# Normalising the even heads' probabilities of the first attention on GpSimd instead of VectorE

## The chip, the core and the metric

The kernel runs on one core of a Trainium2 chip. Its engines each work through a queue of their own, in order: TensorE (PE in the profile, PEld for its weight loads), VectorE (DVE), ScalarE (ACT), GpSimd (POOL) and SyncE (SP), which issues the DMAs. They meet at semaphores. The metric is the device time of one execution in microseconds, as the median of several runs.

## What is computed

Two transformer blocks in a row, in float32, on 1024 tokens of width 1024. The change lies in the first block's attention, which the reference writes so (shortened; 8 heads of 64, a sliding window of 128 on blocks of 128, ALiBi bias, and a sink logit in the denominator):

```python
scores = jnp.einsum('bnqhgd,bnkhd->bnhgqk', q, kb).astype(jnp.float32) * (HEAD_DIM ** -0.5)
scores = jnp.where(valid[None, :, None, None], scores + bias, NEG_INF)
probs = jax.nn.softmax(jnp.concatenate([scores, sink], axis=-1), axis=-1)[..., :-1]
out = jnp.einsum('bnhgqk,bnkhd->bnqhgd', probs.astype(v.dtype), vb)
```

Around it stand a norm, one input projection (`h @ w_in`, six outputs), a pooling mixer, gates and an output projection; the second block, which takes most of the time, has two more attentions and a feed-forward network.

## The kernel before

All products of weights and activations are made of three TensorE passes on split operands: a high part and a low part of each (`Hh`, `Hl` for activations, `Wh`, `Wl` for weights). ScalarE casts the high part of a weight (L2793), and VectorE or GpSimd subtracts it for the low part (L2187, L2903). Such a dense product of 128 rows is 24 matmuls of 512 columns into one of three PSUM banks `D` (L1092).

**The first attention** goes through 32 row steps, `ROWS1`: four pairs of heads `qt`, and eight blocks `b` of 128 queries each. One step handles an even and an odd head side by side, with 256 keys (128 for `b` = 0). A step goes through these stages, each on the engine named:

1. TensorE makes the scores `S` of both heads (L1381, L1382).
2. VectorE adds the bias, writes the logits to `SPs` and takes the row maximum, once per head (L1670), then a small step for the sink (L1676).
3. ScalarE takes the exponentials in place, with their sum (L2520), and that of the sink (L2524).
4. VectorE adds the sink to the sums (L1714) and takes the reciprocal (L1717).
5. The probabilities are multiplied by the reciprocal: the even head's half of `SPs` on VectorE (L1720), the odd head's on ScalarE (L2541).
6. TensorE transposes them into a bank `T` (L1411): four transposes, two for `b` = 0. It waits for both halves.
7. ScalarE casts the high part to `PTa` (L2555), VectorE makes the low part (L1742).
8. TensorE multiplies with the values into the one bank `PV` (L1442); ScalarE and VectorE add its two halves into `C` (L2577, L1764), which frees the bank for the next step.

`SPs` has four buffers, so stage 2 of a step waits for the transposes of the step four before it. Between these pieces TensorE runs the dense products of the projections that are still to come (queries, then gates and pooling), whose results VectorE and ScalarE also take out of PSUM (L1785, L1793, L2599, L1821, L1831).

**What sets the order.** Every engine's work is written as streams: generators that issue instructions and yield an estimated cost. A planner (`Pace`) reads all streams when the kernel is built, plays them forward with those costs, backward for due times, and so on for six rounds, and keeps the order that ends first by its estimate. Costs of the class `Shared` take turns at one port in that play. Each engine then issues its streams in exactly that order. So a stream that is added changes the order of everything that the planner plays beside it. The names of the streams touched are `dve_normalise`, a new `pool_normalise`, and `turned`, which waits for them.

Of the kernel before, what the change touches and what calls it, by code (L numbers as in the profile page):

```python
# [6 lines left out]
ALU = mybir.AluOpType  # L7
# [22 lines left out]
def dve2(n):  # L30
    return Shared(125 + 0.52 * n)
# [14 lines left out]
def pool(n):  # L46
    return Shared(280 + 0.9 * n)
# [217 lines left out]
def two_block_kernel(nc, xt, w1, wo1, w2, wfa, wba, wbb, wo2, wup, wdn, poolw, vec, alibi, relb,  # L265
# [13 lines left out]
    with ExitStack() as scope:  # L279
# [25 lines left out]
        sm = sb(scope, "sm", [128, 96])  # L305
# [770 lines left out]
        def tensor(e, w):  # L1076
# [325 lines left out]
            def turned():  # L1402

                for i, (qt, b) in enumerate(ROWS1):
                    x, kbs = ("t1", qt, b), (0, 1) if b else (1,)
                    w.wait_ge(*at("dve_normalise", "row", qt, b))
                    w.wait_ge(*at("act_normalise", "row", qt, b))
                    free_bank(x)
                    for kb in kbs:
                        for hh in range(2):  # L1410
                            m = e.transpose(psum[bank[x]][:, kb * 256 + hh * 128:kb * 256 + hh * 128 + 128],  # L1411
                                            SPs[:, i % 4, hh, kb * 128:kb * 128 + 128], ident)
                    m.then_inc(*raised("pe_tr", x))
                    yield 109 * 2 * len(kbs)
# [64 lines left out]
        def vector(e, w):  # L1479
# [228 lines left out]
            def normalised():  # L1708
                for i, (qt, b) in enumerate(ROWS1):
                    n = 256 if b else 128  # L1710
                    lo, base = 256 - n, 32 + 16 * (i % 4)
                    ls, es, ri = (sm[:, base + 2 * j:base + 2 * j + 2] for j in (1, 3, 4))
# [5 lines left out]
                    yield 90  # L1718
                    w.wait_ge(*at("dve_normalise", "one", qt, b))
                    e.tensor_scalar(SPs[:, i % 4, 0, lo:256], SPs[:, i % 4, 0, lo:256], ri[:, 0:1], None, ALU.mult).then_inc(  # L1720
                        *raised("dve_normalise", "row", qt, b))
                    yield dve2(n)
                for hd, j in UNITS:
# [1150 lines left out]
        def gpsimd(e, w):  # L2874
# [46 lines left out]
            def bias():  # L2921
                for hd in range(16):
# [35 lines left out]
                    if s and hd > 1:  # L2958
                        w.wait_ge(*at("pool_bias", "band", hd))
                        for x in PAIR_ON_POOL[hd // 2 + 1]:  # L2960
                            yield from weights(x, "pool_bias")

            def mixed():
                for half, n in MIXED:
# [58 lines left out]
            def squares():  # L3023
# [11 lines left out]
                for n in range(2):  # L3035
# [5 lines left out]

            return {"pool_norm": (0, 0, norms()), "pool_weights": (2, 0, lows()), "pool_bias": (1, 0, bias()), "pool_mixed": (0, 0, mixed()),
                    "pool_sums": (1, 0, differences()), "pool_wsums": (2, 0, weight_sums()),
# [425 lines left out]
```

## Time and profile before

| | |
|---|---|
| median of 3 runs | 1787.16 us (1786.97 to 1787.86) |
| the profiled execution, its own time | 1787.27 us |
| its span, first to last instruction | 1785.4 us |
| TensorE busy | 1773.9 us (99%) |
| VectorE busy | 1363.2 us (76%) |
| ScalarE busy | 870.1 us (49%) |
| GpSimd busy | 509.9 us (29%) |
| granted TensorE clock | 0.999 (of its upper level, 2.4 GHz) |

Times of instructions come from one profiled execution; its own time stands 0.11 us above the median, and 1.9 us of it lie outside the span. The row steps of the first attention run from about 60 to 167 us of the span. An engine's busy time is what its instructions cover, so two that overlap count once; the end of a matmul is modelled, and a short stop of TensorE can hide under the end of the matmul before it.

### The profile page before, as it was taken

Reading aid. Unit: us, or ns where it says so; the run is one execution under the profiler, and the core shown is the slowest. Engines: PE = TensorE matmul, PEld = TensorE weight load, DVE = VectorE, ACT = ScalarE, POOL = GpSimd, SP = SyncE. Lnnn points to the kernel's source line nnn. Section 1 sums busy time; section 2 is a strip of 40 time slices with the busy share of each in tenths; the row PEclk is TensorE's granted clock in tenths of the full one; section 3 lists DMA queues with packets and bytes.
Section 4 is the critical chain, followed back from the end, with each engine's and each line's share of the span. In section 5 each row is a group of like instructions: output and inputs, shape, how many; then the busy total and the mean of one; then the engine's idle time right before and its main releaser. Section 6 shows DMA issues by size and latency. Waiting matters only on the chain.

```text
span 1785.4 us, 25273 instructions
## 1 busy us (share of the span) xinstructions
PE 1773.9 (99%) x8825; PEld 1494.7 (84%) x8825; DVE 1363.2 (76%) x2589; ACT 870.1 (49%) x1690; POOL 509.9 (29%) x488
## 2 busy tenths in 40 slices
PE   9999999999999999999999999999999999999998
PEld 7888888877888889988888888888888888888887
DVE  7798574888554788888878897697667678777777
ACT  6697233545333577766566444352223234334334
POOL 0110010013322011132323242026666645324223
PEclk9999999999999999999999999999999999999999
DMA  5101413343333321232226427424444477546233
GB/s 215 48 25 37 147 37 106 131 137 113 113 118 103 107 79 53 77 105 80 69 69 220 137 84 242 144 98 142 159 165 154 159 280 274 182 150 228 101 130 130
DMA packets 83837, 229.71 MB, mean 129 GB/s; under 512 B 8896, under 2 KB 16384, under 8 KB 80640
## 3 DMA queue, kind: packets, MB, share of 16 engines
q1 hardware_dynamic: 83152, 227.67, 38.0%
q8 instruction: 71, 1.16, 0.3%
q14 instruction: 54, 0.44, 0.1%
q10 hardware_dynamic: 560, 0.43, 0.1%
HBM read 163.55 MB, written 55.08 MB: 122 GB/s over the span
## 4 chain that ended last, share of the span: by engine, by line
PE 93%; DVE 3%; ACT 2%; issue 1%; DMA 0%; POOL 0%; POOLq 0%; DVEq 0%; ACTq 0%
PE D L1092 55%; PE S L1092 16%; PE T L1092 7%; PE PV L1459 4%; PE T L1425 3%; PE S L1397 2%; PE S L1398 2%; PE D L1133 2%; PE S L1133 1%; DVE SPs L1670 1%; ACT SPs L2520 1%; DVE C L1764 0%; PE D L1116 0%; PE D L1181 0%; PE PV L1299 0%
## 5 line engine op out<-in xcount | busy, mean ns | idle before, releaser
L2793 ACT CAST Wh<-Wr 128x1024 fp32r<-128x1024 f32 (+2 forms) x188 | 151.1, 804 | 261.5 <-PE D L1092 183.9
L1092 PE MATMUL D<-Hh,Wh 128*128 128x512 f32 x1000 | 263.0, 394 | 0.4 <-DVE xe L2148 0.3
L1092 PE MATMUL D<-Hh,Wl 128*128 128x512 f32 x1000 | 263.0, 393 | 0.0
L1092 PE MATMUL D<-Hl,Wh 128*128 128x512 f32 x1000 | 262.7, 393 | 0.0
L1092 PEld LDWEIGHTS D<-Hh,Wh 128*128 128x128 f32 x1000 | 183.3, 188 | 36.2 <-DVE xe L2148 0.8
L1092 PEld LDWEIGHTS D<-Hh,Wl 128*128 128x128 f32 x1000 | 184.0, 188 | 35.2
L1092 PEld LDWEIGHTS D<-Hl,Wh 128*128 128x128 f32 x1000 | 184.0, 188 | 35.2
L2187 DVE TENSOR_TENSOR Wl<-Wr,Wh 128x1024 fp32r<-128x1024 f32 (+2 forms) x175 | 176.2, 1007 | 42.1 <-ACT Wh L2793 41.5
L2793 ACT CAST Wh<-Sx 128x512 fp32r<-128x512 f32 (+1 forms) x120 | 70.5, 592 | 148.9 <-PE D L1092 81.1
L2187 DVE TENSOR_TENSOR Wl<-Sx,Wh 128x512 fp32r<-128x512 f32 (+1 forms) x120 | 106.9, 898 | 22.0 <-ACT Wh L2793 21.4
L2532 ACT ACTIVATE SP<-SP,sm 128x640 f32<-128x640 f32 (+7 forms) x128 | 94.5, 739 | 52.6 <-DVE sm L1703 51.2
L2990 POOL TENSOR_TENSOR xe<-xe 128x512 f32<-128x512 f32 x56 | 82.8, 1491 | 103.3 <-DVE xe L2077 102.2
L1092 PE MATMUL D<-T,Wh 128*128 128x512 f32 (+1 forms) x456 | 109.9, 382 | 0.0
L2935 POOL TENSOR_SCALAR SP<-nb,cq 128x128 f32<-128x128 f32 (+3 forms) x64 | 51.2, 799 | 176.3 <-PE T L1425 141.9
L1753 DVE TENSOR_TENSOR PTb<-T,PTb 128x512 fp32r<-128x512 f32 (+1 forms) x152 | 90.5, 613 | 13.2 <-ACT PTb L2565 12.0
L1092 PEld LDWEIGHTS D<-T,Wh 128*128 128x128 f32 x456 | 83.6, 188 | 16.8 <-DVE xe L2148 0.4
L2565 ACT CAST PTb<-T 128x512 fp32r<-128x512 f32 (+1 forms) x152 | 76.6, 530 | 40.5 <-PE T L1425 34.5
L1459 PEld LDWEIGHTS PV<-PTb,V 128*128 128x128 f32 x608 | 85.0, 189 | 6.6 <-DVE os L1774 0.5
L1459 PE MATMUL PV<-PTb,V 128*128 128x256 f32 (+1 forms) x608 | 87.5, 278 | 0.0
L1092 PE MATMUL S<-T,Wh 128*128 128x512 f32 (+1 forms) x364 | 86.9, 380 | 0.0
L2148 DVE TENSOR_TENSOR xe<-D,xe 128x512 f32<-128x512 f32 (+1 forms) x76 | 49.3, 655 | 40.5 <-PE D L1092 40.4
L1092 PEld LDWEIGHTS S<-T,Wh 128*128 128x128 f32 x364 | 66.5, 188 | 13.0
(405 smaller groups left out, 3807.8 us busy)
## 6 DMA issues: line engine op xcount, KB each, us to landing
Wr<-w SPq DMA_DIRECT2D x62, 512.0 KB, 3.5
f_scratch<-xe SPq DMA_DIRECT2D x28, 768.0 KB, 5.1
Wr<-wdn SPq DMA_DIRECT2D x34, 512.0 KB, 4.2
Wr<-wo SPq DMA_DIRECT2D x32, 512.0 KB, 3.4
Wr<-wup SPq DMA_DIRECT2D x27, 512.0 KB, 3.9
T<-f_scratch SPq DMA_DIRECT2D x11, 1024.0 KB, 6.1
Hl<-f_scratch SPq DMA_DIRECT2D x10, 1024.0 KB, 5.7
K<-K SPq DMA_DIRECT2D x32, 256.0 KB, 3.3
```

The source lines that it names most:

```text
L1092: m = e.matmul(into, (low if n == 2 else high)(k), (operand_low if n == 1 else operand_high)(k), start=begin and (n, k) == todo[0], stop=( ...
L1133: m = e.matmul(psum[bank[x]][:, :], W[:, j * 128:j * 128 + 128], X[:, half, j, :], start=(j + n == 0), stop=(j == 7 and n == 2))
L1425: m = e.transpose(psum[bank[x]][:, o + i * 128:o + i * 128 + 128], SP[:, SP_AT[hd, 2 * j + q], c0:c0 + 128], ident)
L1459: m = e.matmul(PV[:, qs[0] * 128:qs[-1] * 128 + 128], V2[pr % 2][:, hh, kb, :], P[:, part, o:o + 128 * len(qs)], start=(g + i + part == 0) ...
L1753: e.tensor_tensor(P[:, 1, 0:n], psum[bank[x]][:, 0:n], P[:, 0, 0:n].bitcast(F32), ALU.subtract).then_inc(*raised("dve_pt", *x))
L2148: e.tensor_tensor(xk, psum[bank[x]][:, 0:cs.stop - cs.start], xk, ALU.add).then_inc(*raised("dve_evac", x, half, n))
L2187: e.tensor_tensor(low, src, high.bitcast(F32), ALU.subtract).then_inc(*raised("dve_weights", x))
L2532: e.activation(buf, buf, ACT.Exp, bias=sm[:, base + c:base + c + 1], scale=-1.0, accum_out=sm[:, base + 2:base + 3]).then_inc(*raised("act ...
L2565: e.copy(PTb[:, PT_AT[x], 0, 0:n], psum[bank[x]][:, 0:n]).then_inc(*raised("act_pt", *x))
L2793: e.copy(high, src).then_inc(*raised("act_weights", x))
L2935: e.tensor_scalar(buf, nb[:, s, 0:nk], 1.0, cap, ALU.mult, ALU.add).then_inc(*raised("pool_bias", "biased", hd, qb))
L2990: e.tensor_tensor(xe[:, g % 2, o, :], xe[:, g % 2, a, :], xe[:, g % 2, b, :], ALU.subtract).then_inc(*raised("pool_sums", label, i))
```

## The change

Stage 5 of a row step moves the even head's half from VectorE to GpSimd. The multiplication leaves `dve_normalise`, which keeps the sum and the reciprocal. A new stream `pool_normalise` waits for the reciprocal and makes the same multiplication in place, 28 times on 128 x 256 and 4 times on 128 x 128 elements. The transposes wait for `pool_normalise` and for ScalarE's half. The cost that the planner is given for one changes from `dve2(n)` to `pool(n)`, both of the class `Shared`; for 256 elements it is about twice the old one.

```diff
@@ turned() (TensorE)
-                    w.wait_ge(*at("dve_normalise", "row", qt, b))
+                    w.wait_ge(*at("pool_normalise", qt, b))
                     w.wait_ge(*at("act_normalise", "row", qt, b))
@@ normalised() (VectorE)
                     e.reciprocal(ri, ls).then_inc(*raised("dve_normalise", "one", qt, b))
                     yield 90
-                    w.wait_ge(*at("dve_normalise", "one", qt, b))
-                    e.tensor_scalar(SPs[:, i % 4, 0, lo:256], SPs[:, i % 4, 0, lo:256], ri[:, 0:1], None, ALU.mult).then_inc(
-                        *raised("dve_normalise", "row", qt, b))
-                    yield dve2(n)
@@ gpsimd()
+            def normalised():
+
+                for i, (qt, b) in enumerate(ROWS1):
+                    n = 256 if b else 128
+                    lo, ri = 256 - n, sm[:, 40 + 16 * (i % 4):41 + 16 * (i % 4)]
+                    row = SPs[:, i % 4, 0, lo:256]
+                    w.wait_ge(*at("dve_normalise", "one", qt, b))
+                    e.tensor_scalar(row, row, ri, None, ALU.mult).then_inc(*raised("pool_normalise", qt, b))
+                    yield pool(n)
...
-            return {"pool_norm": (0, 0, norms()), "pool_weights": (2, 0, lows()), "pool_bias": (1, 0, bias()), "pool_mixed": (0, 0, mixed()),
+            return {"pool_norm": (0, 0, norms()), "pool_normalise": (0, 0, normalised()), "pool_weights": (2, 0, lows()), "pool_bias": (1, 0, bias()), "pool_mixed": (0, 0, mixed()),
```

What the planner makes of it, place by place. SyncE's order of DMAs is the same row for row, and on the other engines the order is the same ahead of the first attention and behind it. Within it all four compute engines are rearranged.

On GpSimd, across the whole first attention, there stood before only the low parts of five weights (`Wl`, four pieces each) between the norm ahead of it and the low parts of `C` behind it:

```order
L2882 TENSOR_TENSOR rs_t<-sm,vt 128x4
L2892 TENSOR_TENSOR rs_t<-ms_t,sm 128x4 x2
L2903 TENSOR_TENSOR Wl<-Wr,Wh 128x256 x20
L2915 TENSOR_TENSOR Hl<-C,Hh 128x512 x6
L2892 TENSOR_TENSOR rs_t<-ms_t,sm 128x4 x3
```

Now the first part of that stretch reads (the line numbers are those of the changed kernel; L2965 is the new multiplication):

```order
L2898 TENSOR_TENSOR Wl<-Wr,Wh 128x256 x8
L2965 TENSOR_SCALAR SPs<-SPs,sm 128x128
L2965 TENSOR_SCALAR SPs<-SPs,sm 128x256 x4
L2898 TENSOR_TENSOR Wl<-Wr,Wh 128x256
L2965 TENSOR_SCALAR SPs<-SPs,sm 128x256
L2898 TENSOR_TENSOR Wl<-Wr,Wh 128x256
L2965 TENSOR_SCALAR SPs<-SPs,sm 128x256
L2898 TENSOR_TENSOR Wl<-Wr,Wh 128x256
L2965 TENSOR_SCALAR SPs<-SPs,sm 128x256
L2898 TENSOR_TENSOR Wl<-Wr,Wh 128x256
L2965 TENSOR_SCALAR SPs<-SPs,sm 128x128
```

The third weight's four pieces now stand between the row steps 4 to 8 (counted from 0). The fourth weight's pieces stand in one block between steps 11 and 12, and the fifth's between steps 21 and 22.

On TensorE, before, the transposes of step 12 were followed by one pair of scores and the values of step 10, and then by dense matmuls again:

```order
L1411 MATMUL T<-cst,SPs 128x128 x4
L1381 MATMUL S<-Ks,QQs 128x256
L1382 MATMUL S<-Ks,QQs 128x256
L1381 MATMUL S<-Ks,QQs 128x256
L1382 MATMUL S<-Ks,QQs 128x256
L1442 MATMUL PV<-PTa,Vs 128x256 x4
L1092 MATMUL D<-Hh,Wh 128x512 x8
```

Now, at the same count of dense matmuls, the transposes of steps 12 and 13 are followed by the values of step 11, and by more of the attention, up to step 15's transposes and one more pair of scores, before the next dense matmul:

```order
L1411 MATMUL T<-cst,SPs 128x128 x8
L1442 MATMUL PV<-PTa,Vs 128x256 x4
L1381 MATMUL S<-Ks,QQs 128x256
L1382 MATMUL S<-Ks,QQs 128x256
L1381 MATMUL S<-Ks,QQs 128x256
L1382 MATMUL S<-Ks,QQs 128x256
L1411 MATMUL T<-cst,SPs 128x128 x4
L1381 MATMUL S<-Ks,QQs 128x256
L1382 MATMUL S<-Ks,QQs 128x256
L1381 MATMUL S<-Ks,QQs 128x256
L1382 MATMUL S<-Ks,QQs 128x256
L1442 MATMUL PV<-PTa,Vs 128x256 x4
```

Over the whole attention, its last product with the values now has 12 dense matmuls fewer ahead of it: 496 of 512 columns in place of 508, counted from the start of the kernel. They stand behind it instead; TensorE's work as a whole is the same.

## Rows read from the trace of the kernel before

**Rows 1.** The page: busy time, and the TensorE clock by slices.
```profile
PE 1773.9 (99%) x8825; PEld 1494.7 (84%) x8825; DVE 1363.2 (76%) x2589; ACT 870.1 (49%) x1690; POOL 509.9 (29%) x488
...
PEclk9999999999999999999999999999999999999999
```
**Rows 2.** Windows: start:end, length, busy us of each engine (instructions), granted clock, DMA.
```profile
core 0: us, PE busy (x) PEld busy (x) DVE busy (x) ACT busy (x) POOL busy (x), PEclk, DMA share, GB/s
60.00:167.00 107.00, 105.83 (x623) 89.95 (x622) 100.58 (x379) 94.43 (x301) 8.64 (x12) 1.00 0.09 31
167.00:300.00 133.00, 133.00 (x594) 110.31 (x593) 82.33 (x124) 43.55 (x69) 9.95 (x6) 1.00 0.28 93
300.00:600.00 300.00, 300.00 (x1361) 245.34 (x1360) 195.16 (x286) 134.18 (x223) 64.25 (x54) 1.00 0.35 119
...
200.00:250.00 50.00, 50.00 (x222) 41.39 (x221) 31.07 (x50) 9.71 (x13) 0.00 (x0) 1.00 0.13 43
```
**Rows 3.** Waits of 60 to 167 us: who for whom, us, times, longest.
```profile
PEld PV L1442 <- issue: 3.5, 9, 0.6
...
PEld S L1381 <- DVE sm L1670: 1.2, 3, 0.4
...
PEld T L1411 <- DVE SPs L1720: 0.7, 2, 0.4
...
PE PV L1442 <- DVE C L1764: 0.6, 3, 0.2
...
PEld PV L1442 <- DVE C L1764: 0.3, 1, 0.3
```
**Rows 4.** The tile SPs: duration of each kind, ns min/median/max.
```profile
L2541 ACT ACTIVATE SPs<-SPs,sm x32: 388/510/518, 64.0 to 164.9; 128x256 f32<-128x256 f32 x28, 128x128 f32<-128x128 f32 x4
L1720 DVE TENSOR_SCALAR SPs<-SPs,sm x32: 280/346/589, 64.9 to 165.4; 128x256 f32<-128x256 f32 x28, 128x128 f32<-128x128 f32 x4
```
**Rows 5.** Timeline of VectorE: start us, us, instruction, idle before in brackets.
```profile
87.09 0.34 DVE L1720 TENSOR_SCALAR SPs<-SPs,sm 128x256 f32<-128x256 f32 x1
87.35 0.48 DVE L1670 CUSTOM_DVE_ANT_0 SPs<-S,alb,sm 128x256 f32<-128x256 f32 x1
...
91.25 0.28 DVE L1720 TENSOR_SCALAR SPs<-SPs,sm 128x128 f32<-128x128 f32 x1
91.45 0.15 DVE L1714 TENSOR_TENSOR sm<-sm 128x2 f32<-128x2 f32 x1
...
124.64 0.17 DVE L1717 RECIPROCAL sm<-sm 128x2 f32<-128x2 f32 x1
...
128.23 0.35 DVE L1720 TENSOR_SCALAR SPs<-SPs,sm 128x256 f32<-128x256 f32 x1
```
**Rows 6.** Timeline of GpSimd, here and in the second block's attention.
```profile
76.88 2.93 POOL L2903 TENSOR_TENSOR Wl<-Wr,Wh 128x256 fp32r<-128x256 f32 x4 [17.02 <-ACT Wh L2793]
...
765.02 1.43 POOL L2935 TENSOR_SCALAR SP<-nb,cq 128x256 f32<-128x256 f32 x1
...
786.66 0.37 POOL L2935 TENSOR_SCALAR SP<-nb,cq 128x128 f32<-128x128 f32 x1 [5.59 <-PE T L1425]
...
787.46 0.48 POOL L2935 TENSOR_SCALAR SP<-nb,cq 128x256 f32<-128x256 f32 x1
```
**Rows 7.** Timeline of VectorE, while GpSimd runs a weight's low part.
```profile
78.43 0.70 DVE L1714 TENSOR_TENSOR sm<-sm 128x2 f32<-128x2 f32 x1
...
79.37 0.59 DVE L1720 TENSOR_SCALAR SPs<-SPs,sm 128x256 f32<-128x256 f32 x1
...
96.14 0.68 DVE L1676 TENSOR_TENSOR sm<-sm,vc 128x2 f32<-128x2 f32 x1
...
122.24 0.41 DVE L1714 TENSOR_TENSOR sm<-sm 128x2 f32<-128x2 f32 x1
```
**Rows 8.** The page's groups: a dense matmul, busy us and mean ns.
```profile
L1092 PE MATMUL D<-Hh,Wh 128*128 128x512 f32 x1000 | 263.0, 394 | 0.4 <-DVE xe L2148 0.3
```

More of the change, by code:

```diff
@@ L1709, in normalised @@
                 for i, (qt, b) in enumerate(ROWS1):
-                    n = 256 if b else 128
-                    lo, base = 256 - n, 32 + 16 * (i % 4)
+                    base = 32 + 16 * (i % 4)
                     ls, es, ri = (sm[:, base + 2 * j:base + 2 * j + 2] for j in (1, 3, 4))
```

## The prediction

> **What bounds the kernel now.** I began with the busy times and the clock. TensorE is busy for 99% of the span at the full granted clock in every slice [rows 1], so a change on other engines can win only where TensorE stands still, or lose by making it stand. Next I read the stretch in which the change lies, 60 to 167 us, beside those behind it [rows 2]. TensorE is busy for 105.83 of its 107 us there: 1.17 us of it are idle. VectorE is busy for 100.58 us (94%), ScalarE for 94.43 (88%), GpSimd for 8.64. From 167 to 600 us TensorE shows no idle time at all. Two things follow. VectorE and ScalarE are nearly full in this stretch, but TensorE is fuller, since it fills the gaps of the attention with dense matmuls. And what TensorE gains or loses up to 167 us is passed on to the end, since the stretches behind it are bound by TensorE too and SyncE's order of DMAs is unchanged.
>
> The 1.17 us are not quite all. In a stretch of dense work 222 matmuls fill 50 us, 225 ns each [rows 2], while a dense one lasts 394 ns in the records [rows 8]. So a stop of up to 394 - 225 = 169 ns after such a matmul doesn't show. The waits of TensorE and of its weight loads that carry weight are 18 in number, 3.5 + 1.2 + 0.7 + 0.6 + 0.3 = 6.3 us [rows 3], part of which lies under running matmuls. Eighteen hidden pieces of at most 169 ns make 3.0 us, and with the visible 1.17 the ceiling on any gain here is 4.2 us. What is put down to VectorE alone is 1.2 (scores, whose bank is not yet read), 0.7 (transposes, which wait for the very instruction that is moved), 0.6 and 0.3 (values, whose bank is not yet emptied): 2.8 us.
>
> **What the change removes.** 32 multiplications leave VectorE. They last 346 ns in the median [rows 4], but VectorE overlaps the end of one instruction with the next: the next starts 0.26 us after a multiplication of 256 elements (87.35 - 87.09) and 0.20 us after one of 128 (91.45 - 91.25) [rows 5]. So 28 x 0.26 + 4 x 0.20 = 8.1 us of VectorE's queue. None of it lies on TensorE's path by itself; what it does is delay what stands behind it.
>
> It also shortens the way from the reciprocal to the transposes where VectorE's queue was long: in one step the reciprocal ended at 124.81 and the multiplication began at 128.23, 3.4 us later [rows 5], because of other work ahead of it.
>
> **What it adds.** 32 multiplications on GpSimd. The same operation, with its scalar read from a column, stands in the second block's attention: 0.48 us for 256 elements and 0.37 for 128, and once 1.43 [rows 6]. I take 28 x 0.48 + 4 x 0.37 = 14.9 us of GpSimd, which has 107 - 8.6 = 98 us free. ScalarE's half of the same step takes 0.51 us [rows 4] and starts from the same reciprocal, so with a free GpSimd the pair is ready when ScalarE's half is: the longer duration (0.48 in place of 0.35) is hidden under that. If that cover goes, because ScalarE starts earlier than GpSimd, the transposes come later by GpSimd's lag alone.
>
> Queued behind the new wait on GpSimd are the low parts of three weights, 2.93 us each [rows 6]; their dense products come later by several steps, so I cost their delay at nothing. The other way round, a step's multiplication may stand behind one piece of a weight (a quarter of 2.93, 0.73 us) or, at steps 12 and 22, behind four.
>
> **What the two engines do to each other.** Small VectorE instructions that normally last 0.15 us [rows 5] last 0.70, 0.68 and 0.41 while GpSimd runs a weight's low part, and one multiplication 0.59 in place of 0.35 [rows 7]. That is 0.55 + 0.53 + 0.26 + 0.24 = 1.6 us lost in 8.64 us of GpSimd work [rows 2], 0.18 us for each. At that rate 14.9 us more cost VectorE 2.7 us; as the moved multiplications are themselves a third of the 96 instructions that can be held so (32 each of sum, sink and multiplication), two thirds of it, 1.8 us, is the other bound. I take 2.0. The Trainium skill speaks against the change here: its page "Perfetto Trace Analysis", section "Optimizing Scalar/DVE Operations", says that moving operations between GpSimd and VectorE might not help, since they share a port of SBUF that is locked for a whole instruction. The rows above agree that there is such a loss, but at 0.18 us per us; by the rule at its strongest the 8.1 us would come back in full, which is the last rival below.
>
> So VectorE's load falls by 8.1 - 2.0 = 6.1 us, from 100.6 to 94.5 us of the stretch.
>
> **The order.** The planner puts 12 dense matmuls, 12 x 0.225 = 2.7 us, behind the attention instead of into it. TensorE's work is the same, but the attention has that much less cover. At the one place that front.md shows, four groups of transposes, three of values and three pairs of scores come with no dense matmul between them. I don't cost this at nothing: between 0 and 2.7 us, and take 0.2, since VectorE's own saving up to there, a third of 6.1 us, is about as large as the cover that is lost.
>
> **The sum**, against the profiled execution: the transposes' waits for the moved instruction go (-0.7); of the 2.1 us of scores and values that wait in VectorE's queue half goes (-1.05), as its load falls but stays near 88%; new waits of transposes for GpSimd behind a weight's piece come to about one of 0.73 us, less the slack that most steps have (+0.4); the order +0.2. Together -1.15 us: 1787.27 - 1.15 = 1786.1. The profiled execution stands 0.11 above the median of the runs, so I say 1786.0 for a median.
>
> **The rivals.**
>
> *Nothing moves.* The remaining waits go round the one bank of the values (ScalarE's copy, VectorE's addition), which the change doesn't touch, and TensorE's dense work still decides. For it: nine of the waits, 3.5 us, have no releaser that VectorE's multiplication could be [rows 3]. Against it: the 0.7 us that name it. 1787.2 us, within half a microsecond.
>
> *All of VectorE's waits go*, 2.8 us: 1784.4; with the whole ceiling of 4.2, 1783.0. For it: VectorE's queue is what all named waits wait for. Against it: VectorE stays near 88% busy and in order, and ScalarE at 88% has to be passed by every step too.
>
> *Too little cover.* The packed places make TensorE wait for the chain exponential, reciprocal, multiplication, transpose, cast, low part, which has the same number of stages as before. Price: the 12 matmuls that no longer cover, 2.7 us, with nothing gained: 1787.2 + 2.7 = 1789.9. It decides if the steps arrive no closer together than before.
>
> *The lock eats the saving*, slower. Each of the 64 small VectorE instructions of the stretch (sum and sink) meets a GpSimd multiplication and waits for half of it, 0.24 us: 15.4 us, against 8.1 saved. VectorE then needs 100.6 + 7.3 = 107.9 us in a stretch of 107 us, of which its own waits took 6.4 us before; the stretch grows by up to 7.3 us, 1794.5. It decides from the point where the loss passes 8.1 us for 14.9 us of GpSimd work, 0.54 us per us, three times the rate found above; halfway it gives 1790.8. The Trainium skill's page "SBUF — State Buffer", section "Who interferes with whom", describes such a lock as exclusive, held by whichever instruction starts first. That GpSimd multiplies in the place named is certain from the order, so that the change doesn't do what it says is no rival here.
>
> **How the numbers follow.** A measurement of this kernel can tell about 0.2%, 3.6 us, from no change: the runs shown lie within 0.9 us of each other. Chances: the forecast 0.47, nothing 0.20, all waits go 0.10, too little cover 0.15, the lock 0.08. Only the far end of the third lies over 3.6 us below 1787.2: faster 0.04. Slower takes the upper part of the lock's range, 0.06, and the case that cover and lock come together, 0.02: 0.08. Within 0.2% is left with 0.88. The range runs from the near end of the third case, 1784.2, to a little above the fourth, 1790.0, and leaves out about 0.14.
>
> **What would show it.** The windows of the changed kernel, for the same stretch: VectorE's busy time about 6 us lower, GpSimd's 15 us higher, TensorE's idle time below 1.17 us. The waits: no transposes waiting for VectorE's multiplication, and at most one or two for GpSimd. The tile SPs: 32 multiplications on GpSimd at about 0.48 us. If many last over 0.8 us, or many of VectorE's sums and sinks last 0.4 to 0.7 us as four instructions did before [rows 7], the lock was underestimated. If TensorE's idle time sits between the transposes of steps 12 and 15, it was the cover. The forecast is wrong in kind if TensorE's idle time anywhere behind 167 us changes by over a microsecond, since I take those stretches to be untouched.

## The result, and the profile of the changed kernel

The changed kernel takes 1790.26 us (1789.41 to 1791.32, 22 runs) beside 1787.1 us of the kernel before, measured together: a ratio of 1.0017, with an interval of 1.0011 to 1.0023. It is slower by 3.2 us. That is inside the 0.2% that I had called no change, but clear of the scatter, and 0.3 us beyond the upper end of the range. The profiled execution took 1790.21 us, its span 1788.4 against 1785.4 us.

VectorE is relieved as planned. The page's busy times, then the windows of the first attention and the stretch behind it, which answer to [rows 1] and [rows 2]:

```profile
PE 1775.6 (99%) x8825; PEld 1495.4 (84%) x8825; DVE 1354.0 (76%) x2557; ACT 869.7 (49%) x1690; POOL 539.4 (30%) x520
```
```profile
60.00:167.00 107.00, 104.34 (x613) 88.25 (x612) 93.22 (x346) 93.85 (x301) 38.01 (x44) 1.00 0.09 31
167.00:300.00 133.00, 133.00 (x593) 110.22 (x592) 82.80 (x125) 44.10 (x69) 9.93 (x6) 1.00 0.27 90
300.00:600.00 300.00, 299.75 (x1356) 244.68 (x1355) 193.22 (x277) 131.26 (x216) 64.17 (x54) 1.00 0.35 121
```

VectorE's busy time falls from 100.58 to 93.22 us and GpSimd's rises from 8.64 to 38.01. But TensorE stands idle for 2.66 us where it was 1.17, and starts 613 matmuls in the stretch instead of 623. Behind it TensorE's idle time grows by 0.25 us between 300 and 600 us and hardly changes elsewhere.

The two halves of the normalisation in the view of the tile SPs (ns, min/median/max), to be read beside [rows 4]:

```profile
L2965 POOL TENSOR_SCALAR SPs<-SPs,sm x32: 603/926/1964, 63.6 to 159.0; 128x256 f32<-128x256 f32 x28, 128x128 f32<-128x128 f32 x4
L2536 ACT ACTIVATE SPs<-SPs,sm x32: 386/510/513, 63.7 to 160.3; 128x256 f32<-128x256 f32 x28, 128x128 f32<-128x128 f32 x4
```

A multiplication on GpSimd lasts 0.93 us, twice the 0.48 that I had taken from [rows 6]. The waits of 60 to 167 us (who for whom, us, times, longest):

```profile
PEld PV L1442 <- DVE C L1759: 3.0, 9, 0.5
...
PEld D L1092 <- DVE QQs L1788: 0.9, 1, 0.9
PE PV L1442 <- DVE C L1759: 0.8, 3, 0.4
PEld T L1411 <- POOL SPs L2965: 0.8, 1, 0.8
...
PE D L1092 <- DVE QQs L1788: 0.7, 1, 0.7
PE T L1411 <- DVE PTa L1737: 0.6, 1, 0.6
```

GpSimd is waited for once. The new waits are for VectorE. The longest in total is of the values' weight loads for VectorE's addition, 3.0 us where it was 0.3. Another is of a kind that [rows 3] did not have: a dense matmul (D) that waits until a bank of queries (QQs) is emptied. Where they lie shows in TensorE's timeline (start us, us, instruction, idle before and its releaser):

```profile
102.80 1.03 PE L1411 MATMUL T<-cst,SPs 128*128 128x128 f32 x8
104.03 0.73 PE L1442 MATMUL PV<-PTa,Vs 128*128 128x256 f32 x4 [0.19 <-DVE C L1759]
...
106.15 0.63 PE L1411 MATMUL T<-cst,SPs 128*128 128x128 f32 x4 [0.60 <-DVE PTa L1737]
...
107.55 0.74 PE L1442 MATMUL PV<-PTa,Vs 128*128 128x256 f32 x4 [0.29 <-DVE C L1759]
108.36 0.63 PE L1411 MATMUL T<-cst,SPs 128*128 128x128 f32 x4
109.15 0.38 PE L1381 MATMUL S<-Ks,QQs 128*128 128x256 f32 x1 [0.16 <-DVE sm L1670]
...
110.58 1.19 PE L1092 MATMUL D<-Hh,Wh 128*128 128x512 f32 x4 [0.70 <-DVE QQs L1788]
```

This is the place that the section on the change shows, from the transposes of steps 12 and 13 on: 7.8 us from their start to the next dense matmul, and 1.94 of the 2.66 us of idle time in these five stops.

The dense matmul at 110.58 starts as a bank comes free. The query pair's two banks (call them D2 and D0) are emptied by ScalarE (high part, QQs) and then VectorE (low part). ScalarE's timeline of the kernel before, the second emptying of either bank, and of the changed kernel:

```profile
98.59 0.59 ACT L2599 ACTIVATE QQs<-D 64x512 fp32r<-64x512 f32 x1
...
107.48 0.59 ACT L2599 ACTIVATE QQs<-D 64x512 fp32r<-64x512 f32 x1
```
```profile
105.08 0.59 ACT L2594 ACTIVATE QQs<-D 64x512 fp32r<-64x512 f32 x1
...
114.93 0.60 ACT L2594 ACTIVATE QQs<-D 64x512 fp32r<-64x512 f32 x1
```

In the new order both come 6.5 to 7.5 us later. VectorE's low parts of the first follow at 109.12 and end at 110.53, and the next dense matmul starts at 110.58. Until then its product has no bank, and the attention runs bare. Whether the planner left the place bare for want of a bank, or the other way round, the record doesn't show.

### The profile page after: what moved, and what is told of

It is laid out like the page before. It is cut to its first block, busy times and chain, and to the rows that moved or that the text cites. A ratio compares the mean times of both kernels' runs of the same rounds, so it can differ in the third digit from the quotient of the medians.

```text
span 1788.4 us, 25255 instructions
## 1 busy us (share of the span) xinstructions
PE 1775.6 (99%) x8825; PEld 1495.4 (84%) x8825; DVE 1354.0 (76%) x2557; ACT 869.7 (49%) x1690; POOL 539.4 (30%) x520
## 4 chain that ended last, share of the span: by engine, by line
PE 96%; DVE 2%; ACT 1%; issue 1%; DMA 0%; POOL 0%; POOLq 0%; DVEq 0%; ACTq 0%
PE D L1092 56%; PE S L1092 16%; PE T L1092 7%; PE PV L1459 4%; PE T L1425 3%; PE S L1397 2%; PE S L1398 2%; PE D L1133 2%; PE S L1133 1%; PE PV L1442 1%; PE D L1116 0%; PE D L1181 0%; PE T L1411 0%; PE PV L1299 0%; PE S L1470 0%
## 5 line engine op out<-in xcount | busy, mean ns | idle before, releaser
L1092 PE MATMUL D<-Hh,Wh 128*128 128x512 f32 x1000 | 263.1, 394 | 1.1 <-DVE QQs L1788 0.7
L1092 PE MATMUL D<-Hh,Wl 128*128 128x512 f32 x1000 | 262.8, 393 | 0.0
L1092 PE MATMUL D<-Hl,Wh 128*128 128x512 f32 x1000 | 261.6, 392 | 0.0
L1092 PEld LDWEIGHTS D<-Hl,Wh 128*128 128x128 f32 x1000 | 184.4, 188 | 35.8 <-DVE Hl L1578 0.2
L1092 PEld LDWEIGHTS D<-Hh,Wh 128*128 128x128 f32 x1000 | 183.4, 188 | 37.0 <-DVE QQs L1788 0.9
L1092 PEld LDWEIGHTS D<-Hh,Wl 128*128 128x128 f32 x1000 | 183.9, 188 | 35.1
L1092 PE MATMUL D<-T,Wh 128*128 128x512 f32 (+1 forms) x456 | 109.9, 382 | 0.0
L1092 PEld LDWEIGHTS D<-T,Wh 128*128 128x128 f32 x456 | 83.6, 188 | 16.9 <-DVE xe L2143 0.4
L1092 PE MATMUL S<-T,Wh 128*128 128x512 f32 (+1 forms) x364 | 86.9, 380 | 0.0
L3025 POOL TENSOR_TENSOR nb<-Wr 128x512 f32<-128x512 f32 (+1 forms) x26 | 32.9, 1264 | 151.7 <-DVE Wl L2182 118.6
```

Source lines behind the costliest of these rows:

```text
L1092: m = e.matmul(into, (low if n == 2 else high)(k), (operand_low if n == 1 else operand_high)(k), start=begin and (n, k) == todo[0], stop=( ...
```

## The experiments

Two theories at first. **Order**: the loss is that of the planner's new order, whichever engine multiplies. **GpSimd**: it is that of the engine, whose 0.93 us makes the pair of halves late.

**Six corners: order by engine.** The planner is made to plan for one kernel, and the instructions are issued otherwise (`book.counting` is true while the plan is made). Of the new order with the multiplication on VectorE, behind the reciprocal:

```diff
                     e.reciprocal(ri, ls).then_inc(*raised("dve_normalise", "one", qt, b))
+                    if not book.counting:
...
+                        w.wait_ge(*at("dve_normalise", "one", qt, b))
+                        e.tensor_scalar(SPs[:, i % 4, 0, lo:256], ..., ri[:, 0:1], None, ALU.mult).then_inc(*raised("pool_normalise", qt, b))
```

> Every engine's order is that of the changed kernel, but the multiplication is issued on VectorE again, right behind the reciprocal. Theory O (the new order costs the 3.1 us, through the stretch of steps 12 to 15 without dense matmuls): about 1790 us, TensorE still idle near 104 to 111 us of the span. Theory G (the multiplication on GpSimd lasts 0.93 us and is late): about 1787 us, that idle time gone.

GpSimd's own multiplication is then issued for the plan alone. Of the order before with the multiplication on GpSimd (planned as `dve_even` on VectorE, which the transposes wait for in the plan, and GpSimd's step planned at nothing):

```diff
+                    if book.counting:
+                        ...  # the old multiplication, raising dve_even, for the plan alone
+                    yield dve2(n)
...
@@ gpsimd()
-                    yield pool(n)
+                    yield 0.0
```

> TensorE, VectorE, ScalarE and SyncE keep the order of the kernel before, and the multiplication runs on GpSimd. Theory O: 1786 to 1787.5 us, TensorE's idle time in 60 to 167 us near the 1.17 of before. Theory G: 1789 to 1791 us, with transposes waiting for GpSimd.

Two more leave the even heads' multiplication out, in either order; nothing waits for it.

> The order of the kernel before, and the even half isn't multiplied at all (its probabilities stay unnormalised). The most that freeing VectorE of this work can give with that order. Theory O: 1785 to 1787 us. Theory G says the same. If it is 1787 or more, VectorE's 8.1 us were worth nothing to TensorE.

> The order of the changed kernel, and the even half isn't multiplied at all (its probabilities stay unnormalised), so no engine is late on its account. Theory O: 1789 to 1790.5 us although there is less work than in any other. Theory G: 1785 to 1787 us.

| | on VectorE | on GpSimd | left out |
|---|---|---|---|
| order before | 1787.1 (kernel before) | 1786.0, 0.9993 [0.9984, 1.0002] | 1785.9, 0.9993 [0.9984, 1.0002] |
| new order | 1796.9, 1.0053 [1.004, 1.0067] | 1790.3 (changed kernel) | 1790.6, 1.0018 [1.0009, 1.0027] |

The engine theory falls: with the multiplication left out altogether, the new order is as slow as with it on GpSimd. Its stops are the same five; here is TensorE's timeline of that run, to be laid beside the one above:

```profile
104.42 0.74 PE L1443 MATMUL PV<-PTa,Vs 128*128 128x256 f32 x4 [0.17 <-DVE C L1760]
106.54 0.63 PE L1412 MATMUL T<-cst,SPs 128*128 128x128 f32 x4 [0.60 <-DVE PTa L1738]
107.93 0.74 PE L1443 MATMUL PV<-PTa,Vs 128*128 128x256 f32 x4 [0.29 <-DVE C L1760]
109.53 0.39 PE L1381 MATMUL S<-Ks,QQs 128*128 128x256 f32 x1 [0.15 <-DVE sm L1671]
110.96 1.20 PE L1092 MATMUL D<-Hh,Wh 128*128 128x512 f32 x4 [0.70 <-DVE QQs L1789]
```

The price of the order is the step down each column: 4.3 us with the multiplication on GpSimd (1790.3 - 1786.0), 4.7 with it left out.

With the order before, GpSimd gains 1.1 us (its interval still reaches no change), and leaving the work out gains no more in the median, though each instruction on GpSimd still lasts 0.93 us. It isn't hidden altogether: the trace has three waits for it, and the attention of the run without it is 0.76 us shorter. Windows and waits of that run, order before, on GpSimd:

```profile
60.00:167.00 107.00, 105.57 (x627) 90.91 (x626) 94.25 (x347) 94.45 (x301) 39.54 (x44) 1.00 0.09 31
```
```profile
PEld T L1411 <- POOL SPs L2971: 1.3, 2, 0.9
...
PE PV L1442 <- DVE C L1765: 0.7, 2, 0.5
...
PE T L1411 <- POOL SPs L2971: 0.5, 1, 0.5
...
PEld S L1381 <- DVE sm L1670: 0.3, 1, 0.3
```

The first corner missed by far under both theories. The new order puts other work on VectorE where the multiplication used to stand; issued on VectorE all the same, TensorE waits for the values' addition for 3.6 us, and the window holds 579 matmuls:

```profile
60.00:167.00 107.00, 99.99 (x579) 82.88 (x578) 98.84 (x369) 91.78 (x294) 9.15 (x12) 1.00 0.08 25
```

**The planner told the true cost.** Would a right price give a better order? `yield pool(n)` becomes `yield Shared(280 + 2.53 * n)`, the 0.93 us measured.

> The changed kernel with the planner told 280 + 2.53 n for the multiplication (0.93 us for 256 elements as measured) in place of 280 + 0.9 n, so it makes its whole plan anew; the DMA order changes in places too. If the wrong cost led the planner to the bare stretch: 1785.5 to 1787.5. If the planner goes wrong whatever the cost: 1788 to 1792.

1792.52 us, 1.0029 [1.0018, 1.0041]: a miss. The whole plan shifts, DMAs included. The first scores start 3.3 us later (63.64 against 60.31), before any of this work, and TensorE stands idle for 2.43 us between 300 and 600 us. Inside the attention it is idle for only 1.55 us. So most of this loss lies elsewhere, and the run says little on the cause. But it marks a limit: it has 16 dense matmuls more inside than the kernel before (332 against 316 of line L1092 up to the last values), 3.6 us of work, and its attention lasts 118.19 us, 3.5 longer than the 114.73 before.

**Emptying a bank in time.** From here on the kernel is the changed one, with single steps of the finished plan moved. First bank D2 alone, its four steps on ScalarE and VectorE put back behind steps 7 to 9:

```diff
+        shifted("scalar", "act_evac", 18, "act_o", 15)
+        shifted("scalar", "act_evac", 19, "act_o", 17)
+        shifted("vector", "dve_evac", 29, "dve_o", 17)
+        shifted("vector", "dve_evac", 30, "dve_o", 19)
```

> The changed kernel, but ScalarE's and VectorE's halves of emptying the dense bank D2 (the queries of the fourth pair, QQs from D2) stand where they stood before, behind row steps 7 to 9 instead of behind steps 10 and 11. TensorE's order is that of the changed kernel. If the late emptying costs only the wait of the next dense matmul at the end of the bare stretch: about 0.7 us less than 1790.3, 1789.5. If it costs nothing: 1790.3. If VectorE's and ScalarE's order is the whole cause: 1787.

Then two dense groups of four moved into the bare place as well, the number inside the attention unchanged:

```diff
+        shifted("tensor", "pe_dense", 128, "pe_pv", 11)
+        shifted("tensor", "pe_dense", 129, "pe_qk", 19)
```

> As the run with the bank emptied early, and in addition two groups of four dense matmuls of that bank stand inside the bare stretch, one ahead of the scores behind step 11's values, one behind the next scores but one; the multiplication stays on GpSimd. If the missing cover of steps 12 to 15 is the cause: TensorE's idle time of some 2 us between 103 and 111 us mostly goes, and the time is 1787.5 to 1788.7. If it was only the attention's own chain that was late: 1789.5 to 1790.5.

1789.08 us (1.001 [1.0001, 1.0019]) and 1789.69 (1.0014 [1.0005, 1.0023]). The wait for the bank goes, the others stay or move: in the second, values wait for VectorE's addition five times, 2.0 us. Emptying D2 early gives about 1.2 us back, though its interval and that of the changed kernel overlap. Shifting dense matmuls about inside the attention gives nothing more.

**The 12 dense matmuls put back.** Three groups of four are taken from behind the last values and put in behind the transposes of step 13 and two pairs of scores, with D2 emptied early:

```diff
+        regrouped((174, 175, 176), (('pe_tr', 13), ('pe_qk', 18), ('pe_qk', 19)))
```

> As the run with the bank emptied early (new order, multiplication on GpSimd), but three groups of four dense matmuls that stood behind the attention's last product with the values stand inside it: behind the transposes of step 13 and behind two of the next three scores. Its last product has 508 dense matmuls ahead of it again, not 496. Theory L (the attention takes as long as VectorE's and ScalarE's chain needs, whatever TensorE does between; dense matmuls put into it cost nothing, those taken out cost their 225 ns each): 12 x 0.225 = 2.7 us less than 1789.1, less what the attention grows: 1786.3 to 1787.3. Theory P (single late places, such as steps 12 to 15, cost the time): as the run with dense matmuls only moved within the attention, 1789 to 1790.

1789.94 us (1788.24 to 1791.13; 1.0014 [1.0005, 1.0023]): the time that theory P gave, not theory L. The five stops are gone, but the added groups reach the next bank sooner, and D0 is still emptied late:

```profile
117.32 1.20 PE L1092 MATMUL D<-Hh,Wh 128*128 128x512 f32 x4 [2.20 <-DVE QQs L1788]
```

**The counter-test**: the order before, on GpSimd, with three dense groups moved out behind the last values, `regrouped((142, 148, 154), ...)`.

> The order of the kernel before with the multiplication on GpSimd (1786.0 us), but three groups of four dense matmuls are taken out of the attention, from between steps 16 and 23, and stand behind its last product with the values; nothing else is moved. Theory L: up to 2.7 us more, 1788.0 to 1788.7. Theory P: no bare stretch arises at one place, so 1785.8 to 1786.8.

1796.71 us, 1.005 [1.0038, 1.0063], far from both expectations: 10.7 us over the same order with the 12 inside, four times the 2.7 that they take. In this order VectorE meets the emptying of those groups at its old place, and stands there for TensorE, with the attention's additions queued behind it. The waits of 110 to 180 us:

```profile
DVE D L1786 <- PE D L1092: 7.3, 4, 3.6
PE PV L1442 <- DVE C L1765: 6.9, 7, 2.1
```

So it prices an in-order queue behind late work, not the missing cover.

**Both banks early.** D0's five steps are moved too. The first places were ahead of step 12's logits, with the 12 matmuls inside and then without,

```diff
+        shifted("scalar", "act_evac", 20, "act_o", 21)
+        shifted("scalar", "act_evac", 21, "act_pt", 12)
+        shifted("vector", "dve_evac", 31, "dve_o", 19)
+        shifted("vector", "dve_evac", 32, "dve_o", 21)
+        shifted("vector", "dve_evac", 33, "dve_pt", 12)
```

> The changed kernel with the emptying of both of the next dense banks (the query pair's D2 and then D0) moved ahead of the normalisations on ScalarE and VectorE, and three dense groups (12 matmuls) taken from behind the last PV and put in ahead of steps 14 to 19. If dense matmuls missing inside the attention, for want of an emptied bank, are the whole cause: 1786.3 to 1787.3 us, the 2.2 us wait at 117 us of the run without the second bank's emptying gone, TensorE's idle time below 1.5 us. If something else of the new order costs the time: 1788 to 1790.

> The changed kernel with both banks emptied early as above, and the dense groups left where the changed kernel has them. If it is the place of the 12 dense matmuls that costs: about 1789 us, as with the first bank alone. If the late emptying by itself costs, through the waits of TensorE: 1787 to 1787.5.

and then behind step 15's logits, again with and without:

```diff
+        shifted("scalar", "act_evac", 20, "act_exp", 52)
+        shifted("scalar", "act_evac", 21, "act_pt", 14)
+        shifted("vector", "dve_evac", 31, "dve_normalise", 29)
+        shifted("vector", "dve_evac", 32, "dve_max", 55)
+        shifted("vector", "dve_evac", 33, "dve_normalise", 33)
```

> As the run with three dense groups put back in and one bank emptied early; the second bank (D0) is now emptied about 4 us earlier, in places where VectorE and ScalarE stand idle in that run (behind step 15's logits at 109 us), and not ahead of the logits of step 12 as in the run before this one, where VectorE stood 1.6 us for ScalarE's half at 105 us. If missing cover for want of an emptied bank is the whole cause: 1786.3 to 1787.5 us, no stop of TensorE over 0.7 us between 100 and 125 us. If the new order has another cost: 1788.5 to 1790, with TensorE's stops gone or not.

> The same places of emptying both banks, with the dense groups where the changed kernel has them (12 fewer inside the attention). If the place of these 12 decides: about 2 us over the run with them inside, 1788.5 to 1789.5. If emptying the banks in time is enough: within 0.5 us of that run.

They took 1789.37 (1.0012 [1.0003, 1.002]), 1792.46 (1.0027 [1.0017, 1.0037]), 1788.37 (1.0006 [0.9997, 1.0015]) and 1791.89 us (1.0025 [1.0015, 1.0035]). None was what the missing cover alone would give: each repair made a stop of its own. VectorE's low part needs both of ScalarE's halves, and stood waiting in front of work that TensorE needed. VectorE's timeline of the third:

```profile
111.97 0.69 DVE L1788 SCALAR_TENSOR_TENSOR QQs<-D,QQs 64x512 fp32r<-64x512 f32 x1 [2.37 <-ACT QQs L2594]
```

With the low parts behind that, the changed kernel's order, D2 and D0 emptied in time, and the 12 dense matmuls first inside and then outside:

```diff
-        shifted("vector", "dve_evac", 32, "dve_max", 55)
-        shifted("vector", "dve_evac", 33, "dve_normalise", 33)
+        shifted("vector", "dve_evac", 32, "dve_normalise", 33)
+        shifted("vector", "dve_evac", 33, "dve_pt", 14)
```

> As the run before, but VectorE's two low parts from bank D0 stand 1 and 2 us later, behind the additions of the values and the reciprocal of step 16, since in the run before the first of them stood 2.4 us for ScalarE's second half (110 to 112 us) and held the values back by 1.6 us. If stops of TensorE for a late or badly placed emptying are all that is left of the loss: 1786.3 to 1787.5 us, TensorE's stops in 100 to 125 us below 0.6 us. If the new order costs something else: 1788 or more with the stops gone.

> Both banks emptied early as in the run that brought the loss to nothing, with the dense groups left where the changed kernel has them, 12 matmuls fewer inside the attention. If the two are needed together: 1789 to 1790, about as with one bank alone (1789.1), TensorE's stops at 104 to 111 us still there. If the emptying alone is the cause: 1787 to 1787.7.

**1787.18 us with them inside, 1.0 [0.9991, 1.0009]; 1790.36 with them outside, 1.0017 [1.0008, 1.0026].** Against the kernel before, the loss is gone in the first and whole in the second, which is 0.4 us above what I expected of it. Against the same work in the order before (1786.0) the first still lacks 1.2 us. In all three pairs with both banks early the 12 matmuls inside are worth as much: 3.1, 3.5 and 3.2 us. Only the last pair is clean, since in the first two the attention is also 1.4 and 1.1 us longer without them; and with D2 alone early they were worth nothing (1789.94 against 1789.08). What the last two runs share, TensorE's timeline tells: the first scores, two scores around the place, and the last group of values of the run with them inside, then of the run with them outside.

```profile
60.26 0.22 PE L1381 MATMUL S<-Ks,QQs 128*128 128x128 f32 x1
...
100.32 0.39 PE L1381 MATMUL S<-Ks,QQs 128*128 128x256 f32 x1 [0.19 <-DVE sm L1670]
...
114.66 0.39 PE L1381 MATMUL S<-Ks,QQs 128*128 128x256 f32 x1 [0.51 <-DVE sm L1670]
...
174.85 0.64 PE L1442 MATMUL PV<-PTa,Vs 128*128 128x256 f32 x4
```
```profile
60.48 0.22 PE L1381 MATMUL S<-Ks,QQs 128*128 128x128 f32 x1
...
100.55 0.39 PE L1381 MATMUL S<-Ks,QQs 128*128 128x256 f32 x1 [0.20 <-DVE sm L1670]
...
114.81 0.39 PE L1381 MATMUL S<-Ks,QQs 128*128 128x256 f32 x1 [0.63 <-DVE sm L1670]
...
175.03 0.64 PE L1442 MATMUL PV<-PTa,Vs 128*128 128x256 f32 x4
```

From the first scores to the start of the last group of values it is 114.59 and 114.55 us, and between the two scores at the place 14.34 and 14.26, with 32 dense matmuls there in the first run and 20 in the second. Twelve more inside make the attention no longer.

## The cause in one table

The runs can be read together. In the changed kernel's order the attention lasts as long as its chain through ScalarE and VectorE does, and dense matmuls inside are free as long as there is a bank and TensorE has idle time for them to fill (in the run with the planner's true cost, whose order is another, 16 more came with an attention 3.5 us longer); those left over follow behind at 0.225 us each [rows 2]. That the chain sets the length is read from what TensorE waits for, and from the last two runs. So the time against before should differ by the change of the attention's length (start of the first scores to start of the last group of values, from each trace) plus 0.225 us for each dense matmul fewer inside:

| kernel | attention, us | dense inside | worked out | measured median |
|---|---|---|---|---|
| before | 114.73 | 508 | 1787.1 | 1787.1 |
| changed | 114.54 | 496 | 1789.6 | 1790.3 |
| order before, GpSimd | 114.00 | 508 | 1786.4 | 1786.0 |
| order before, left out | 113.24 | 508 | 1785.6 | 1785.9 |
| new order, VectorE | 120.58 | 496 | 1795.7 | 1796.9 |
| new order, left out | 114.87 | 496 | 1789.9 | 1790.6 |
| D2 early | 113.85 | 496 | 1788.9 | 1789.1 |
| D2 early, two groups moved within | 114.26 | 496 | 1789.3 | 1789.7 |
| D2 early, 12 inside | 115.94 | 508 | 1788.3 | 1789.9 |
| order before, 12 outside | 122.01 | 496 | 1797.1 | 1796.7 |
| D0 ahead of step 12, 12 inside | 116.27 | 508 | 1788.6 | 1789.4 |
| D0 ahead of step 12, 12 outside | 117.67 | 496 | 1792.7 | 1792.5 |
| D0 behind step 15, 12 inside | 115.68 | 508 | 1788.1 | 1788.4 |
| D0 behind step 15, 12 outside | 116.76 | 496 | 1791.8 | 1791.9 |
| D2 and D0 early, 12 inside | 114.59 | 508 | 1787.0 | 1787.2 |
| D2 and D0 early, 12 outside | 114.55 | 496 | 1789.6 | 1790.4 |

For the changed kernel that is 114.54 - 114.73 + 12 x 0.225 = +2.5 us. It explains 2.5 of the 3.2 us. The table is off by 0.1 to 0.8 us in the other rows, and by 1.2 and 1.6 in two. In part that is because a length is of one execution and a median of many. The profiled executions of these two rows took 1796.0 and 1788.24 us; worked out from the profiled execution of the kernel before, 1787.27, they come to 1795.8 and 1788.5. For the changed kernel 0.4 us is left in this way (1790.21 against 1789.8), of which 0.25 us is idle time between 300 and 600 us, where there was none [rows 2]. "D0 ahead of step 12, 12 outside" then misses by 1.4 us (1794.32 against 1792.9). The run with the planner's true cost is left out, since it starts its attention late and has another number inside.

A part of the table is mere bookkeeping: TensorE has hardly any idle time from the attention to 1000 us, so what lengthens the attention must come out at the end. What the traces add is the price of the 12. From the start of the last group of values to the end of the span it is 1610.0 to 1611.1 us in the seven traces with 508 inside, and 1612.6 to 1614.5 us in the nine with 496: 2.9 us apart in the mean. Traces of one group differ by up to 1.9 us there, so a few tenths of a single row can't be placed.

## Why the prediction was wrong, step by step

**What bounds the kernel** was read rightly: TensorE, and up to 167 us only through its waits. VectorE's saving came near: forecast 6.1 us net, measured 7.4 in the new order and 6.3 in the order before (100.58 against 94.25).

**The step that failed is "The order".** I had priced it between 0 and 2.7 us, the time of the 12 dense matmuls, and took 0.2, because VectorE's saving up to that place, a third of 6.1 us, seemed as large as the lost cover. The corners put it at 4.3 us, beyond my upper bound: the 12 matmuls, an attention 0.54 us longer than in the old order with the same work (114.54 against 114.00), and about 1 us that I can't place. The saving in VectorE's load isn't a saving in the attention's length: against the kernel before, that shortened by 0.19 us, and by 0.73 in the old order. What stands between two steps is a chain through three engines, and the stops in the new order are for the chain's last link (C, PTa), once for the logits (sm), and for the bank. The order showed four groups of transposes and three pairs of scores with no dense matmul between (and two groups of values, where I had counted three); I should have taken that for what it was, a stretch as long as its chain.

The rival "too little cover" gave 1789.9 and had the mechanism and the place (steps 12 to 15); the mark named for it, idle time between those transposes, is the timeline shown above. It got 0.15 where the forecast got 0.47. That its time came within 0.4 us is partly luck: it had 2.7 us lost and nothing gained, where the runs have 4.3 lost and 1.1 gained.

What neither had is the emptying of the banks, which moved behind the attention's steps. The dense matmuls can't go in without it, as the 2.20 us stop shows. Emptying both banks early without them gives nothing, as the last run shows; D2 alone gave 1.2 us.

**The rest of the sum came out near, in the old order.** Without the order's 0.2 the terms make -1.35 us; measured -1.1, with an interval that reaches from -2.9 to +0.4. The waits say more of the terms. Those for the moved multiplication are gone, as forecast (-0.7). Of the 2.1 us of scores and values that waited for VectorE 1.0 is left, the half that was forecast. New waits for GpSimd were put at +0.4, and there are three, 1.8 us together, part of it under running matmuls. A slip in the range: the near end of the third case is 1787.2 - 2.8 = 1784.4, not 1784.2; nothing hangs on it.

**GpSimd's duration** was mis-sized, 0.48 for a measured 0.93, so 14.9 us for 29.4 (38.01 - 8.64). The row I took it from [rows 6] is a multiplication with a second operation, and I took the form to make no difference. It did no harm in the medians, as leaving it out changes nothing.

**The lock** was over-priced: 2.0 us taken. In the new order GpSimd works 29 us more, and VectorE's small sums and sinks last 11.2 us in all, where they lasted 11.1 before and 11.0 with the multiplication left out. In the old order they last 12.5 us against 11.1 with it left out, and five of the seven long ones there met the low part of a weight. The changed kernel, ns min/median/max:

```profile
L1713 DVE TENSOR_TENSOR sm<-sm x32: 136/153/677, 63.1 to 158.5; 128x2 f32<-128x2 f32 x32
```
```profile
L1676 DVE TENSOR_TENSOR sm<-sm,vc x32: 142/155/433, 61.6 to 157.3; 128x2 f32<-128x2 f32 x32
```

The medians before were 153 and 152 ns. The four long ones of [rows 7] all met the low part of a weight, and I spread their loss over all of GpSimd's work. Whether another of its operations locks as the low part does, the rows hadn't told. The runs say that this multiplication seldom does: in the changed kernel, of the 11 sums and sinks that met one and no low part, ten last 0.14 to 0.16 us. The one that doesn't, on VectorE and GpSimd:

```profile
65.90 0.41 DVE L1713 TENSOR_TENSOR sm<-sm 128x2 f32<-128x2 f32 x1
```
```profile
65.83 0.92 POOL L2965 TENSOR_SCALAR SPs<-SPs,sm 128x256 f32<-128x256 f32 x1 [1.62 <-DVE sm L1716]
```

The rule of the Trainium skill that was weighed there ("Perfetto Trace Analysis", section "Optimizing Scalar/DVE Operations"), that such a move might not help because of the shared port, isn't borne out for this operation: VectorE's busy time in the stretch, 93.22 us, is 0.6 us above that of the same order with the multiplication left out (92.58).

**"Wrong in kind"** it was not: behind 167 us TensorE's idle time grew by 0.25 us between 300 and 600 us and changed by no more than 0.1 elsewhere.

## What to carry to other kernels

Where one engine fills its gaps with independent work, count that work on either side of the chain in the old and the new order: here each piece that fell behind the chain cost its full time, however much the chain's engines were relieved. Look then for what the filler needs (a bank emptied, an operand), since a planner that moves this later takes the cover away. And try a move of work between engines in the old order first: here that version, 1786.0 us, is the best that does all the work (if not clear of no change), and the re-planning is the whole loss.

## What the runs showed of the hardware that was not expected

**One operation on GpSimd is slower than two.** One run, 1790.61 us, gave each of four successive steps another form of the multiplication; the fourth adds the reciprocal instead of multiplying, so that part of the result is another.

```diff
...
+                    if form == 0: m = e.tensor_scalar(row, row, ri, None, ALU.mult)
+                    elif form == 1: m = e.tensor_scalar(row, row, 1.0, ri, ALU.mult, ALU.mult)
+                    elif form == 2: m = e.tensor_scalar(row, row, ri, 0.0, ALU.mult, ALU.add)
+                    else: m = e.tensor_scalar(row, row, 1.0, ri, ALU.mult, ALU.add)
...
```

> The order of the changed kernel, with the multiplication in four forms by row step, in place each time: the scalar column alone; 1.0 and then the column; the column and then + 0.0; 1.0 and then + the column, as in the second block's attention (these steps' probabilities come out wrong). If the two-operation form is the fast one, the last three last 0.48 us and the first 0.93. If it is working in place, all four last 0.93. If it is the column as first operand, the first and third last 0.93, the others 0.48.

Its view of the tile SPs (L2967 is the first form, L2969 to L2973 the others; half of the first form's are 128 x 128):

```profile
L2967 POOL TENSOR_SCALAR SPs<-SPs,sm x8: 597/764/1349, 63.6 to 149.3; 128x128 f32<-128x128 f32 x4, 128x256 f32<-128x256 f32 x4
L2969 POOL TENSOR_SCALAR SPs<-SPs,sm x8: 475/480/482, 65.8 to 153.0; 128x256 f32<-128x256 f32 x8
L2971 POOL TENSOR_SCALAR SPs<-SPs,sm x8: 473/474/1556, 66.6 to 156.0; 128x256 f32<-128x256 f32 x8
L2973 POOL TENSOR_SCALAR SPs<-SPs,sm x8: 479/480/482, 68.6 to 159.4; 128x256 f32<-128x256 f32 x8
```

With a second operation 256 elements take 0.48 us, with one alone 0.93 (median of the changed kernel; the four in this run 1.03 in the mean). Neither the write in place nor the side of the column matters.

**A starved place cost a stretch of clock.** In the run with both banks early ahead of step 12's logits and the 12 matmuls outside, TensorE was busy for 1.48 of 4 us, with one stop of 2.28 us among shorter ones, and then ran at the lower of its two levels, 1.2 GHz. Its windows (the granted clock is the third figure from the end):

```profile
105.00:109.00 4.00, 1.48 (x8) 1.07 (x8) 2.37 (x12) 3.52 (x12) 0.94 (x2) 0.98 0.00 0
109.00:115.00 6.00, 5.49 (x22) 4.96 (x23) 5.17 (x20) 3.86 (x18) 0.41 (x2) 0.50 0.00 0
...
116.00:120.00 4.00, 4.00 (x26) 3.48 (x25) 2.53 (x11) 2.99 (x10) 1.02 (x2) 1.00 0.02 4
```

It makes 22 matmuls in 6 us at 0.50 and 26 in 4 us at 1.00; a score's second matmul lasts 0.41 us in the first stretch and 0.28 in the second. That is a part of this execution's 1794.32 us, the longest of its nine; how much of the median, 1792.46, it makes isn't shown. In the changed kernel the clock stays at 1.00 over the whole of 60 to 167 us, so its loss isn't that.
